# A transformer stack on one core: smaller first loads, gates turned behind the compression, latent heads kept token-major

## The edit

- The first loads are cut smaller and ordered anew: 16 columns of the parameters, the identity and the first 256 columns of x come first, under one semaphore; the rest of the parameters later. The warm-up has 8 products and, behind the first transposes, 3 more, in place of 13. In the first unit the products with the high weights start as soon as those are ready; those with the low weights follow. The small tables and silu(c) move some slots back.
- The transposes of the gates (`misc`) move from slot 20 to slot 21, behind the compression's products; what ScalarE and VectorE do on them moves along.
- In the first context block the modulation's total (`ada_total`) moves from slot 3 to slot 7, its preparation by three slots.
- Latent heads: the scores are eight 64x64 products, one for each chunk and direction, in place of four of 128x128. The outputs are made token-major: scores and queries are the stationary operands, values and states the moving ones. The sum of squares comes from ScalarE's accumulation, without a product with ones; VectorE scales each token, TensorE turns the head back with two transposes in slot 4 of the next block, and VectorE writes the readout.

The diff, with little context and without repeats of one replaced line:

```diff
--- before.py
+++ after.py
...
 ADA_CTX = 8
 ADA_G2 = 20
+ADA_LATE = {B_CTX: 3}
 MOD_READS = (8, 16, 20)
...
         TRI = at("tri", HB0 + 26 * K, [P, 2, P], U32)
         OSQ = at("hg_osq", HB0 + 27 * K, [P, T])
-        ORS = at("hg_ors", HB0 + 28 * K, [P, T])
+        ON = at("hg_on", HB0 + 28 * K, [P, 2, P])
+        HSS, HRS = TINY[:, 42:44], TINY[:, 44:46]
         VMID = [HV, HX1, HX0]
...
             x_tok = a["x"].rearrange("(z p) d -> p z d", p=P)
-            sp.dma_start(PR[:, :], a["prm"]).then_inc(S("prm_loaded"), 16)
-
-            sp.dma_start(IDN[:, :], a["ident"]).then_inc(S("ident_loaded"), 16)
+            sp.dma_start(prm("g_mix_pre", 0, 16), a["prm"][:, 0:16]).then_inc(S("first_loaded"), 16)
+            sp.dma_start(IDN[:, :], a["ident"]).then_inc(S("first_loaded"), 16)
+            sp.dma_start(X[:, :, 0:T], x_tok[:, :, 0:T]).then_inc(S("first_loaded"), 16)
             for b in range(B_WOUT):
                 for j in range(4):
                     src = rows(a["w_in"], j * 4 * P, P * CH_AT[b], P * block_chunks(b))
+                    if b == 0 and j == 0:
+                        sp.dma_start(RAW[:, 0, 0:2, :], src[:, 0:2, :]).then_inc(S("w_first"), 16)
+                        sp.dma_start(X[:, :, T:2 * T], x_tok[:, :, T:2 * T]).then_inc(S("x_loaded0"), 16)
+                        sp.dma_start(RAW[:, 0, 2:4, :], src[:, 2:4, :]).then_inc(S("w_loaded0"), 16)
+                        continue
                     if b == 0:
                         sp.dma_start(cols512(X, j), cols512(x_tok, j)).then_inc(S(f"x_loaded{j}"), 16)
-                    if b == 0 and j == 0:
-                        sp.dma_start(RAW[:, 0, 0:2, :], src[:, 0:2, :]).then_inc(S("w_first"), 16)
-                        sp.dma_start(RAW[:, 0, 2:4, :], src[:, 2:4, :]).then_inc(S("w_loaded0"), 16)
-                    else:
-                        weight_tile(b, j, src)
+                    if b == 0 and j == 1:
+                        sp.dma_start(PR[:, 16:NPRM], a["prm"][:, 16:NPRM]).then_inc(S("prm_loaded"), 16)
+                    weight_tile(b, j, src)
             blocks(B_WOUT, 4, a["w_out"])
...
             own(pool.memset(SEL[:, :].bitcast(F32), 0.0))
             pool.memset(SEL[:, 31:32].bitcast(F32), 1.0).then_inc(S("ones_ready"), 1)
+            pool.wait_ge(S("w_loaded0"), 16)
             for dst, name in ((ONEHOT, "onehot"), (TADD, "tab_add"), (REL, "rel_bias")):
...
                 elif not last:
                     hi(b + 1, g, s + SPLIT_LEAD - UPB)
-                if s == 0:
+                if s == ADA_LATE.get(b, 0):
                     ada_top(b)
...
-            act.wait_ge(S("prm_loaded"), 16)
-            act.activation(TINY[:, 64:96], prm("c", 0, 32), ACT.Exp, scale=-1.0).then_inc(S("exp_c"), 1)
+            act.wait_ge(S("first_loaded"), 48)
             round_gain(0, 0, "g_mix_pre")
...
                     act.wait_ge(S("gelu_arg"), 1)
                     act.activation(GT[:, 2, :], GT[:, 1, :], ACT.Exp, scale=-1.0).then_inc(S("gelu_exp"), 1)
+                    act.wait_ge(S("misc_nat"), 1)
+                    act.activation(MISC[:, :, 0:24], MISC[:, :, 0:24], ACT.Exp, scale=-1.0).then_inc(S("gate_exp"), 1)
                 if s == WIN_SLOTS + 3:
...
                     own(act.activation(RSTD[32:40, :], RSTD[32:40, :], ACT.Exp, scale=-1.0))
                     act.activation(RSTD[32:40, :], RSTD[32:40, :], ACT.Ln, bias=ONE[32:40, 0:1]).then_inc(S("misc_ln"), 1)
-                if s == S_MISC + 2:
-
-                    act.wait_ge(S("misc_nat"), 1)
-                    act.activation(MISC[:, :, 0:24], MISC[:, :, 0:24], ACT.Exp, scale=-1.0).then_inc(S("gate_exp"), 1)
                 u = unit_at.get(s - D_T)
...
                     if s + 3 < 8:
                         round_gain(0, s + 3, "g_mix_pre")
+                    if s == 3:
+                        act.wait_ge(S("prm_loaded"), 16)
+                        act.activation(TINY[:, 64:96], prm("c", 0, 32), ACT.Exp, scale=-1.0).then_inc(S("exp_c"), 1)
                     if s == MIX_FIRST:
...
             def lat_square(h):
+
                 act.wait_ge(S("hg_o"), h + 1)
-                act.activation(OSQ[:, :], PB[1][:, 0:T], ACT.Square).then_inc(S("hg_osq"), 1)
+                for tb in range(2):
+                    ins = act.activation(OSQ[:, P * tb:P * tb + P], PB[1][:, P * tb:P * tb + P], ACT.Square, accum_out=HSS[:, tb:tb + 1])
+                ins.then_inc(S("hg_osq"), 1)
 
             def lat_log(h):
+
+                act.wait_ge(S("hg_osq"), h + 1)
                 if h:
-                    act.wait_ge(S("hg_out"), h)
-                act.wait_ge(S("hg_oss"), h + 1)
-                act.activation(ORS[:, :], PB[2][:, 0:T], ACT.Ln, bias=prm("eps"), scale=1.0 / P).then_inc(S("hg_oln"), 1)
+                    act.wait_ge(S("hg_out"), 2 * h)
+                act.activation(HRS, HSS, ACT.Ln, bias=prm("eps"), scale=1.0 / P).then_inc(S("hg_oln"), 1)
 
             def lat_rstd(h):
                 act.wait_ge(S("hg_oln"), h + 1)
-                act.activation(ORS[:, :], ORS[:, :], ACT.Exp, scale=-0.5).then_inc(S("hg_ors"), 1)
+                act.activation(HRS, HRS, ACT.Exp, scale=-0.5).then_inc(S("hg_ors"), 1)
...
                 if s == 0:
                     gate_log(0)
-                    gate_sigmoid(0)
-                if s == 1:
                     lat_log(HG - 1)
                     lat_rstd(HG - 1)
-
+                    gate_sigmoid(0)
                 if s in (3, 4, 6):
...
             def ada_step(b, s):
 
-                if s == 1:
+                if s == ADA_LATE.get(b, 0) + 1:
                     ada_rest(b)
...
-            ec = TINY[:, 64:96]
-            dve.wait_ge(S("exp_c"), 1)
-            own(dve.tensor_scalar(ec, ec, 1.0, None, ALU.add))
-            own(dve.reciprocal(ec, ec))
-            own(dve.tensor_tensor(SIL[:, :, :].rearrange("p k z -> p z k"), ec.rearrange("p (z k) -> p z k", z=2),
-                                  prm("c", 0, 32).rearrange("p (z k) -> p z k", z=2), ALU.mult))
-
+            def silu_c():
+
+                ec = TINY[:, 64:96]
+                dve.wait_ge(S("exp_c"), 1)
+                own(dve.tensor_scalar(ec, ec, 1.0, None, ALU.add))
+                own(dve.reciprocal(ec, ec))
+                own(dve.tensor_tensor(SIL[:, :, :].rearrange("p k z -> p z k"), ec.rearrange("p (z k) -> p z k", z=2),
+                                      prm("c", 0, 32).rearrange("p (z k) -> p z k", z=2), ALU.mult))
+
+            dve.wait_ge(S("first_loaded"), 48)
             rest_gain(0, 0, "g_mix_pre")
...
                 if s == S_CMM + 1:
                     compress_gelu_arg()
+                    misc_by_token()
                 if s == S_GELU + 1:
                     compress_gelu()
+                    gates_by_token()
                 if s == S_GELU + 3:
...
                 if s == S_MISC:
                     misc_sums()
-                if s == S_MISC + 2:
-                    misc_by_token()
-                if s == S_MISC + 3:
-                    gates_by_token()
                 if s in FOX_SLOT:
...
                     if s + 3 < 8:
                         rest_gain(0, s + 3, "g_mix_pre")
-                    if s == 0:
+                    if s == 5:
+                        silu_c()
+                    if s == 3:
                         tables()
...
                 ins.then_inc(S("hg_st"), 1)
 
+            def lat_scale(h):
+
+                dve.wait_ge(S("hg_ors"), h + 1)
+                for tb in range(2):
+                    ins = dve.tensor_scalar(ON[:, tb, :], PB[1][:, P * tb:P * tb + P], HRS[:, tb:tb + 1], None, ALU.mult)
+                ins.then_inc(S("hg_out"), 1)
+
             def lat_out(h):
-                dve.wait_ge(S("hg_ors"), h + 1)
-                ps, rs, dst = PB[1][:, 0:T], ORS[:, :], OH[:, h, :]
+
+                dve.wait_ge(S("hg_oturned"), h + 1)
+                ps, dst = PB[1][:, 0:T], OH[:, h, :]
                 if h >= HG // 2:
-                    ps, rs = (v.rearrange("p (c r) -> p c r", r=ROWS) for v in (ps, rs))
-                    dst = dst.rearrange("p (r c) -> p c r", r=ROWS)
-                dve.scalar_tensor_tensor(dst, ps, prm("hg_norm", h), rs, ALU.mult, ALU.mult).then_inc(S("hg_out"), 1)
+                    ps, dst = ps.rearrange("p (c r) -> p c r", r=ROWS), dst.rearrange("p (r c) -> p c r", r=ROWS)
+                dve.tensor_scalar(dst, ps, prm("hg_norm", h), None, ALU.mult).then_inc(S("hg_out"), 1)
...
                         if s == 1:
                             lat_decays(h)
+                            if h > 0:
+                                lat_scale(h - 1)
                         if s == 4:
                             lat_keys(h)
-                        if s == 3 and h > 0:
-                            lat_out(h - 1)
+                            if h > 0:
+                                lat_out(h - 1)
...
```

(92 more changed lines are left out.)

## What the kernel has to compute

```python
def first_block(x, ...):
    h = rmsnorm(x, g_mix_pre[l])
    mix = hybrid_mixer(h, w_in[l], w_out[l], cmp_pe[l], phik_w1[l], ...)   # ga = gates, fc = forget gates, from h @ w_in
    x = x + rmsnorm(mix, g_mix_post[l])
    ...

def second_block(x, c, ctx, c_ctx, w_ada, b_ada, ...):
    silu_c, silu_cc = jax.nn.silu(c), jax.nn.silu(c_ctx)
    m_lat = (silu_c @ w_ada[layer] + b_ada[layer])[:, None, :]
    m_ctx = silu_cc @ w_ada[layer] + b_ada[layer]
    ...

def _chunk_scan(q, k, v, log_f, s0):      # chunks of 64 tokens, heads of 128, eight heads, both directions
    a = jnp.cumsum(log_f.reshape(b, n, CHUNK, h, dk), axis=2)
    scores = jnp.einsum("bnihd,bnjhd->bnhij", qc * jnp.exp(a - a_mid), kc * jnp.exp(a_mid - a))
    scores = jnp.where(tril, scores, 0.0)
    o_intra = jnp.einsum("bnhij,bnjhe->bnihe", scores, vc)
    upd = jnp.einsum("bnjhd,bnjhe->bnhde", kc * jnp.exp(a_end - a), vc)
    ...
    o_inter = jnp.einsum("bnihd,bnhde->bnihe", qc * jnp.exp(a), s_start)
    return (o_intra + o_inter).reshape(b, l, h, dv), s_fin

def readout(o, g):                        # per head and token
    o = o * lax.rsqrt(jnp.mean(o * o, axis=-1, keepdims=True) + EPS) * gain
    return o.reshape(bb, l, HG_WIDTH) * jax.nn.silu(g)
```

## The kernel as it stood

| | before |
|---|---|
| time, median of 3 runs | 2659.76 us (2659.14 to 2660.0) |
| the profiled execution: own time, span | 2664.66 us, 2662.9 us |
| granted clock of TensorE over the span, share of full speed | 0.996 |
| busy: TensorE, VectorE, ScalarE, GpSimd | 99%, 70%, 50%, 11% |
| DMA from 8 to 24 us of the span | 386 to 391 GB/s, 16 engines full |
| granted clock from 12 to 20 us; DVE and ACT from 1229 to 1237 us | 0.79 and 0.78; busy 7.66 and 7.06 of 8 us |
| `p_gemm` passes behind the wait for `proj` (from 80.18 us) | 12 in 5.42 us; from 92.85 us 30 in 7.19 us |
| `p_gemm` passes behind the longest wait for `ada_tops` (from 1235.20 us) | 23 in 4.80 us |
| the compression's products (L2331), their operand `cmp_z` | from 85.59 us; written from 81.25 to 83.25 us |

### One profiled run, no edit

How to read it: one execution, slowest core, us unless ns; L and a number is a source line. 1 busy time by engine, 2 the same in 40 slices (tenths; PEclk the granted TensorE clock), 3 DMA queues, 4 the chain that set the end, 5 groups by cost and what they waited for, 6 DMA issues and landing times.

```text
span 2662.9 us, 42405 instructions
## 1 busy us (share of the span) xinstructions
PE 2631.2 (99%) x17956; PEld 2396.3 (90%) x17956; DVE 1854.5 (70%) x2227; ACT 1338.8 (50%) x1774; POOL 279.7 (11%) x258
## 2 busy tenths in 40 slices
PE   9999999999999999999999999999999999999998
PEld 8788886998998988988999899999899898998997
DVE  5555666799999777787678866677655685446555
ACT  5454454554444444466774345666454444443443
POOL 1232321010000000000010211110000000000011
PEclk9999999999999999999999999999999999999999
DMA  9545553568777788876566744445657785555553
GB/s 300 169 154 159 157 175 135 200 249 298 269 285 284 279 310 294 292 269 195 168 214 238 269 131 145 143 143 206 215 184 248 254 301 205 190 189 190 190 182 119
DMA packets 289260, 572.32 MB, mean 215 GB/s; under 512 B 9718, under 2 KB 32529, under 8 KB 288624
## 3 DMA queue, kind: packets, MB, share of 16 engines
q1 hardware_dynamic: 283376, 548.69, 60.5%
q0 software_dynamic: 5696, 20.92, 2.7%
HBM read 565.78 MB, written 3.27 MB: 214 GB/s over the span
## 4 chain that ended last, share of the span: by engine, by line
PE 95%; DVE 2%; ACT 1%; issue 1%; POOL 0%; ACTq 0%; DVEq 0%; POOLq 0%
PE p_gemm L2172 51%; PE p_gemm L2221 32%; PE p_gemm L2198 3%; PE p_b L2389 1%; DVE w_lo L1258 1%; PE p_b L2420 1%; PE p_b L2586 1%; PE p_b L2652 1%; PE p_b L2595 1%; PE p_b L2250 1%; PE p_b L2482 1%; ACT w_hi L701 0%; PE p_b L2296 0%; PE p_gemm L2191 0%; PE p_b L2403 0%
## 5 line engine op out<-in xcount | busy, mean ns | idle before, releaser
L1258 DVE TENSOR_TENSOR w_lo<-w_raw,w_hi 128x1024 fp32r<-128x1024 f32 (+2 forms) x872 | 1067.1, 1228 | 692.6 <-ACT w_hi L701 691.5
L701 ACT ACTIVATE w_hi<-w_raw 128x1024 fp32r<-128x1024 f32 (+2 forms) x872 | 899.1, 1033 | 1187.9 <-PE p_gemm L2172 670.1
L2172 PE MATMUL p_gemm<-h_hi,w_hi 128*128 128x256 f32 x2928 | 831.9, 284 | 3.5 <-DVE h_lo L1348 1.6
L2172 PE MATMUL p_gemm<-h_lo,w_hi 128*128 128x256 f32 x2928 | 824.2, 281 | 0.0
L2172 PE MATMUL p_gemm<-h_hi,w_lo 128*128 128x256 f32 x2928 | 824.2, 281 | 0.0
L2172 PEld LDWEIGHTS p_gemm<-h_hi,w_hi 128*128 128x128 f32 x2928 | 553.6, 189 | 12.7 <-issue 8.2
L2172 PEld LDWEIGHTS p_gemm<-h_lo,w_hi 128*128 128x128 f32 x2928 | 553.8, 189 | 0.9
L2172 PEld LDWEIGHTS p_gemm<-h_hi,w_lo 128*128 128x128 f32 x2928 | 553.4, 189 | 0.0
L2221 PE MATMUL p_gemm<-w_hi,a_hi 128*128 128x512 f32 (+1 forms) x1056 | 405.1, 384 | 0.1
L2221 PE MATMUL p_gemm<-w_hi,a_lo 128*128 128x512 f32 (+1 forms) x1056 | 404.3, 383 | 0.0
L2221 PE MATMUL p_gemm<-w_lo,a_hi 128*128 128x512 f32 (+1 forms) x1056 | 404.1, 383 | 0.0
(11 more groups left out here) (413 smaller groups left out, 2488.5 us busy)
## 6 DMA issues: line engine op xcount, KB each, us to landing
w_raw<-in_w_mlp SPq DMA_DIRECT2D x124, 1024.0 KB, 5.2
w_raw<-in_w_in SPq DMA_DIRECT2D x107, 1024.0 KB, 5.4
ada_w<-in_w_ada SPq DMA_DIRECT2D x96, 1024.0 KB, 6.1
w_raw<-in_w_up SPq DMA_DIRECT2D x64, 1024.0 KB, 8.8
w_raw<-in_w_down SPq DMA_DIRECT2D x64, 1024.0 KB, 9.6
w_raw<-in_w_out SPq DMA_DIRECT2D x32, 1024.0 KB, 5.1
w_raw<-in_w_in SPq DMA_DIRECT2D x36, 768.0 KB, 4.6
cmp_w<-in_phi_w POOLq DMA_DIRECT2D x2, 2048.0 KB, 16.0
```

The source lines that it names most:

```text
L701: act.activation(WH[:, s % 4, :, 0:n], RAW[:, s // 2, 2 * (s % 2):2 * (s % 2) + 2, 0:n], ACT.Copy)\
L1258: dve.tensor_tensor(WL[:, s % 4, :, 0:n], RAW[:, s // 2, 2 * (s % 2):2 * (s % 2) + 2, 0:n], WH[:, s % 4, :, 0:n].bitcast(F32), ALU.subtrac ...
L2172: ins = pe.matmul(dst, w[:, s % 4, kk, cols], x[:, k, :], start=k == 0 and m % 2 == 0 and i == 0, stop=k == KC - 1 and i == 2, skip_group_ ...
```

## Timing with the edit

Change in run time: -0.25%.

| | before | after |
|---|---|---|
| median of 9 runs each | 2661.61 us (2658.51 to 2664.66) | 2654.11 us (2652.85 to 2656.4) |
| ratio of the times, 95% interval | | 0.9975 (0.9965 to 0.9984) |
| the profiled execution: own time, span | 2664.66, 2662.9 us | 2652.85, 2651.1 us |

The change took 7.5 us off (4 to 9 by the interval). 21.5 us were forecast, and 2629 to 2647 us; the time lies above that range. The two profiled executions differ by 11.8 us in their spans, more than the medians: the one of before is the slowest of its nine runs.

A forecast was written before the change was run, and what follows sets the result against it. TensorE, busy 99% of the span, was taken to bound the kernel. Start 5.5, modulation 6, gates 1 and latent heads 9 summed to 21.5 us, so 2638 us, between 2629 and 2647.

The forecast's parts named there:

- The start: Kernel start: unit 0 ends near 12.3 us instead of 18.5; 5.5 us of those 6 counted as gain.
- The gates: Gates' transposes: 2.5 us wait and 2.5 us low clock go, but compression's operand is ready only at 83.25; gain 1 us.
- The modulation's total: First context block: the 4.4 us wait and the slow stretch behind it, some 2 too much, go; gain 6 us.
- The latent heads: Eight latent heads: cheaper state products, scores and square sum, 1.3 us a head; 9 us in all, as overlap may be partial.
- the state products: Latent heads: 64-column products alternating between the array's halves overlap, so these fall from 1.73 to about 0.9 us.
- The scores: Latent heads: should fall from 0.89 to about 0.55 us.
- The square sum's saving: Latent heads: the square sum of 0.43 us becomes transposes of 0.22.
- The way to a slower kernel: Small products don't overlap, heads wait for longer chains, late loads eat the start: about 2668 us; slower given 0.02.

## Looking back

### Why the prediction was wrong

**The main cause.** The kernel became 7.5 us faster, and the latent heads alone account for it: with only their change in the kernel before, the time fell by 6.9 us, from 2661.5 to 2654.59. Within them it is the products with the states, token-major with 64 stationary columns: 1.73 us a head became 1.02, 5.7 us over eight heads, of a total of 6.2 that the traces show there. With the same products grouped by the half that they write, 3.8 of it were lost again. The rest of the change nearly cancels. By the traces of kernels that differ in one part, moving the modulation's total gained 3.0 us, the new start 0.7, and the gates' move lost 1.85: 6.2 + 3.0 + 0.7 - 1.85 = 8.1, beside the measured 7.5. The start's 0.7 is within what executions differ by, and the medians do not show it: with the old start put back the kernel took 2653.52 us, and with the new start but the modulation's total back in its old place 2657.30 on the same chip, 3.8 us more, of which the total accounts for 3.0.

**What limits the kernel** was said rightly: TensorE is busy 99% before and after, and only its idle, slow or shortened stretches count.

**The start, forecast at 5.5 us, is the largest miss.** The prediction had the first unit end near 12.3 us; it ended at 14.5. The warm-up ended at 7.70 and not 6.8, since the first 16 passes took 0.41 us each, where the mean of the old 26 is 0.34; and a table load of 1.28 us stood on the path. The old program's first activation was the exponential for silu(c), which loaded its table at 0.73 us while everything waited; the change moved that back, and the load fell between the first transposes and their rounding. The Trainium skill, page "ScalarE: Activation LUTs", section "What ACT_TABLE_LOAD costs", gives about 1283 ns for any table set; the trace agrees, with 1.28 us, and the activation behind it began 0.01 us later. Still TensorE was 3.6 us ahead by 61 us. The step that failed is that this would reach the end. At 76.53 us TensorE stood before the compression, whose operand VectorE wrote until 82.4, only 0.8 us earlier than before (80.5 against 81.3 us for its first piece). The wait grew to 5.97 us. With the start of before put back, the wait was 3.21 us and the kernel only 0.8 us slower in its trace, and not slower in its median. The prediction computed this very wait, for the gates, and did not carry the start's gain into it.

**The gates, forecast at a gain of 1 us, lost 1.85.** The wait that came in place of the old one was foreseen (80.0 to 83.25 us; with the start of before it was 80.10 to 83.31). What failed is the 2.5 us of low clock that was to be saved. That fall was not there in every execution: in another kernel with the same program there and the same wait of 2.5 us the granted clock stayed at 1.00, and twelve passes took 2.99 us, not 5.42. Behind the new wait of 3.2 us or more the clock was at 0.50 when the products began in every one of five traces, and the compression's 64 passes took 8.43 to 9.48 us where 7.10 are the full clock's. The 1.85 us compare two traces, in one of which the old wait had left the clock full; against the trace of before, where it had not, the gates' move came out 0.87 us ahead. The medians side with a loss: the kernel with the latent heads alone took 2654.59 us, and with the gates' move and the modulation's total added 2653.52, 1.07 us less, where the total alone gave 3.0. With the compression two slots later the wait was 0.32 us and the 64 passes took 7.10 us; that kernel ran in 2649.72 us, beside 2653.52 on the same chip for the kernel with the old start and the early compression. It kept 3.2 of the 5.0 us that it was ahead behind the compression, since the attention scores then waited 1.95 us for a bank and the clock fell to 0.50 behind that wait.

**The modulation's total, forecast at 6 us, gained 3.0** against a kernel that has only that part undone, and 4.0 between the traces of before and after. The mechanism held: the wait of 4.4 us and the slow clock behind it went. The term was too large by waits that it put at some 0.4 us (it counted 6 of 4.4 + 2): VectorE was busy for 10.93 of 11 us there, and TensorE waits 1.9 us for its low parts. The rest of the missing 3 us was not traced.

**The latent heads, forecast at 9 us, gained 6.2,** 0.78 us a head where 1.3 were said. The overlap of products that alternate between the halves of the array was read rightly from the attention's products: the state products fell to 1.02 us (about 0.9 said), and to only 1.51 when those that write the upper half came first and those for the lower half after them; the other 0.22 of the 0.71 us were not separated. The Trainium skill, page "TensorE: Matmul & The Clock Gate", Part 3, "Measured speedup vs the span model", has 2.38 times for three products of 32 columns in separate column groups; here two groups of 64 gave 1.7 times (1.73 over 1.02), a part of it from the order alone. The scores fell as well, from 0.89 to 0.61 us, but none of that arrived: the outputs wait for a chain that starts before the scores, and the wait grew from 0.15 to 0.44 us. With the large scores put back the eight heads took 232.43 us, 232.42 with the small ones. The square sum's saving of 0.21 us a head hardly shows either: between a head's outputs and the next turn it is 17.75 us before and 17.70 after; the cause stays open.

**The way to a slower kernel** that the prediction named came true in its last part only, the start eaten, though by a wait of TensorE for a computed operand and not by late loads.

### What to carry to other kernels

When a stream is brought forward at one point, follow it to the next place where it meets a result of a side chain, and ask whether that chain moves too; two gains that meet in one wait count once. Before pricing a low clock behind a wait, look whether it fell in more than one execution. When a wait has been removed, look at the next one: a bank or an operand that was ready in time may no longer be. And small products on TensorE pay where TensorE itself is what ends last in that stretch; here the products with the states did, and the scores did not.

### What the runs showed of the hardware

A wait of TensorE of 2.5 us was followed by half the clock in one execution (0.50 from 79.6 to 82.5 us) and by the full clock in another (1.00), with the same program in that stretch. A wait of 1.95 us, after 4.4 us of the stream's products at full clock, was followed by half the clock too (0.50 from 98 to 100 us, in the kernel with the compression two slots later). Between the profile of before and that of the kernel with the latent heads alone such differences are 2.7 us behind the first wait and 0.9 us around the modulation's total. These 3.6 us are more than half of the spread of the nine runs of before (2658.51 to 2664.66 us). In the 11 runs of the kernel with the modulation's total back in its old place, three of the four slowest (2658.40 to 2658.86 us) had a mean granted clock of 0.995 over the span, the five fastest (2655.28 to 2657.19) 0.997. That the clock makes the whole of the spread was not shown.

Products of 128 rows, 64 stationary and 128 moving columns took 1.02 us for 16 passes when neighbours wrote different halves of the partitions, and 1.51 us when they were grouped by half, where 16 passes with 128 stationary and 64 moving columns took 1.73 us.
